# Weight blocks and caches stored as contiguous rows per partition, and the first four blocks held back for the latent

**Profiler page.** How to read it: one execution, slowest core, us unless ns; L and a number is a source line. 1 busy time by engine, 2 the same in 40 slices (tenths; PEclk the granted TensorE clock), 3 DMA queues, 4 the chain that set the end, 5 groups by cost and what they waited for, 6 DMA issues and landing times.

```text
span 3106.7 us, 41081 instructions; the slowest of 8 cores (3083.7 to 3106.7 us)
## 1 busy us (share of the span) xinstructions
PE 2908.3 (94%) x15468; PEld 1393.2 (45%) x15468; DVE 1290.7 (42%) x1952; ACT 998.4 (32%) x1707; POOL 289.5 (9%) x317
## 2 busy tenths in 40 slices
PE   3878899889999999999998998989999999999997
PEld 2334455544444444444444444544444444444443
DVE  2115633555540442443444345435540442443445
ACT  3035677444222220220226146344322220220223
POOL 1012420000001001001000000000001001001001
PEclk9778999999999999999999999989999999999999
DMA  9989866585948659758757995674946748647658
GB/s 203 153 126 141 133 103 110 82 149 132 120 64 111 77 69 107 76 78 115 88 75 169 157 160 95 109 164 139 113 57 92 82 56 92 77 67 87 76 69 123
DMA packets 362711, 333.71 MB, mean 107 GB/s; under 512 B 43478, under 2 KB 343302, under 8 KB 354582
## 3 DMA queue, kind: packets, MB, share of 16 engines
q0 software_dynamic: 331536, 263.48, 65.1%
q1 hardware_dynamic: 30982, 67.60, 7.0%
HBM read 533.68 MB, written 44.07 MB: 186 GB/s over the span
## 4 chain that ended last, share of the span: by engine, by line
PE 84%; DMA 4%; DVE 4%; ACT 3%; issue 2%; SPq 1%; POOL 0%; another core or an unknown queue 0%; DVEq 0%; ACTq 0%; POOLq 0%
PE PS L1225 39%; PE PS L1239 18%; PE PS L1052 8%; PE PS L1199 7%; PE PS L1049 3%; PE PS L1161 1%; PE PS L1179 1%; PE PS L961 1%; DMA M<-xs 1%; DMA M<-w_in 1%; DMA M<-w_mod 1%; PE PS L972 1%; DMA M<-xp 1%; DVE stats L1736 1%; SPq L2020 1%
## 5 line engine op out<-in xcount | busy, mean ns | idle before, releaser
L1225 PE MATMUL PS<-M 128*128 128x512 bf16 x5632 | 1220.3, 380 | 9.4 <-ACT M L1439 5.6
L1225 PEld LDWEIGHTS PS<-M 128*128 128x128 bf16 x5632 | 551.2, 98 | 676.3 <-issue 15.4
L1239 PE MATMUL PS<-M 128*128 128x512 bf16 x2816 | 614.9, 381 | 0.0
L1821 DVE SCALAR_TENSOR_TENSOR M<-PS,taps,M 128x1023 f32<-128x1023 f32 (+1 forms) x176 | 225.5, 1281 | 767.9 <-ACT M L1450 767.9
L1450 ACT ACTIVATE M<-PS,taps 128x1024 f32<-128x1024 f32 x176 | 211.6, 1204 | 936.0 <-PE PS L1225 936.0
L1239 PEld LDWEIGHTS PS<-M 128*128 128x128 bf16 x2816 | 275.9, 98 | 334.0 <-issue 7.2
L1052 PE MATMUL PS<-M 128*128 128x512 bf16 x1536 | 400.4, 392 | 7.3 <-ACT M L1349 3.8
L1824 DVE SCALAR_TENSOR_TENSOR M<-PS,taps,M 128x1023 f32<-128x1023 f32 (+1 forms) x176 | 225.5, 1281 | 18.7 <-DVE M L1821 0.5
L1199 PE MATMUL PS<-M 128*128 128x512 bf16 x1024 | 225.2, 381 | 1.6 <-ACT M L1407 0.8
L1841 DVE TENSOR_TENSOR M<-PS,M 128x512 f32<-128x512 f32 x192 | 126.9, 687 | 233.8 <-PE PS L1239 233.8
L1898 POOL DMA_DIRECT2D M<-w_up x96 | 109.7, 1150 | 1185.5 <-PE PS L1225 633.8
(11 more groups left out here) (185 smaller groups left out, 2093.2 us busy)
## 6 DMA issues: line engine op xcount, KB each, us to landing
M<-w_up POOLq DMA_DIRECT2D x80, 1024.0 KB, 17.4
M<-w_mod POOLq DMA_DIRECT2D x24, 2048.0 KB, 27.2
M<-w_down POOLq DMA_DIRECT2D x32, 1408.0 KB, 12.5
M<-w_in POOLq DMA_DIRECT2D x18, 2048.0 KB, 25.4
M<-xs SPq DMA_DIRECT2D x16, 1024.0 KB, 13.2
M<-w_out POOLq DMA_DIRECT2D x8, 2048.0 KB, 19.9
M<-xp SPq DMA_DIRECT2D x16, 1024.0 KB, 7.7
ys<-M SPq DMA_DIRECT2D x8, 1024.0 KB, 6.0
```

What stands on the lines that cost most here:

```text
L1225: m = e.matmul(out=bank(pb + tb), lhsT=W[:, c, hf * 256 + ci * 128:hf * 256 + (ci + 1) * 128], rhs=hT[:, c, tb * 512:(tb + 1) * 512], star ...
L1239: m = e.matmul(out=bank(b), lhsT=gT[:, k, t * 128:(t + 1) * 128], rhs=W[:, k, :], start=k == 0, stop=k == 10)
L1821: e.scalar_tensor_tensor(out=a3[:, :, 1:ln], in0=p3[:, :, 0:ln - 1], scalar=taps[:, 0, ch:ch + 1], in1=a3[:, :, 1:ln], op0=ALU.mult, op1=A ...
```

**Timings so far.**

| | before |
|---|---|
| device time, median of 3 | 3108.99 us (3102.43 to 3112.34) |
| profiled execution, its own time | 3108.2 us |
| span of its slowest core | 3106.7 us |
| spans of the 8 cores | 3083.7 to 3106.7 us |
| TensorE busy | 2908.3 us (94%) |
| mean granted TensorE clock, 8 cores | 0.966 to 0.980 |
| HBM read | 533.68 MB |
| last tile of the latent landed (chain of waits) | 43.2 us |
| TensorE busy, granted clock, 80 to 120 us | 28.43 of 40 us, 0.68 |
| TensorE busy, granted clock, 600 to 1000 us | 384.25 of 400 us, 0.99 |

**Computes.**

```python
sh1, sc1, ga1, sh2, sc2, ga2 = split(silu(cond) @ w_mod + b_mod, 6)     # w_mod 2048 x 12288
h = rms_norm(x, g_attn_pre) * (1 + sc1) + sh1
qa, ka, va, qb, kb, vb = project(h, w_in)                               # w_in 2048 x 4608
# group A: full attention (context) or 8 x 16 windows plus cached context keys (latent)
# group B: grouped queries, RMS-normed q and k, rotary and cached keys on the latent
x = x + ga1 * rms_norm(concat(oa, ob) @ w_out, g_attn_post)             # w_out 2048 x 2048
h = rms_norm(x, g_ffn_pre) * (1 + sc2) + sh2
u = depthwise_conv3(h @ w_up) + conv_b                                  # w_up 2048 x 11264
val, gate = split(u, 2)
x = x + ga2 * rms_norm((silu(gate) * val) @ w_down, g_ffn_post)         # w_down 5632 x 2048
```

**Patch.** The host stores each weight block and each cache half so that what one partition receives is one contiguous row, and the kernel fetches a block by one transfer of 128 such rows. An up-projection block, before two transfers (value and gate half), becomes one with one semaphore; each cache tensor, before two transfers a half, becomes one. The cast stays in the transfer. Blocks 0 to 3 of the plan (`c1_0`, `in1qA0`, `c1_1`, `c1_2`) are issued only after tile 1, 4, 6 and 7 of the latent has landed.

```diff
+X_FIRST = {0: 1, 1: 4, 2: 6, 3: 7}
...
-    w_mod = din("w_mod", (D, 6 * D)).ap()
+    w_mod = din("w_mod", (24, 128, 8192)).ap()
...
-    w_in = din("w_in", (D, 4608)).ap()
+    w_in = din("w_in", (9, 128, 8192)).ap()
...
-    w_up = din("w_up", (D, 2 * DFF)).ap()
+    w_up = din("w_up", (128, 44 * 4096)).ap()
...
-    w_down = din("w_down", (DFF, D)).ap()
+    w_down = din("w_down", (16, 128, 5632)).ap()
...
                 name, kind, arg, size, a, _ = p.w[i]
                 for o in ends:
                     q.wait_ge(*to(*o))
-                W, ws = w_view(name), w_sems(name)
-                if kind == "col":
-                    c0 = arg[0] * D + arg[1] * 512
-                    e.dma_start(out=W, in_=w_mod3[:, :, c0:c0 + 512]).then_inc(*dma_by(ws[0], name))
-                elif kind == "in":
-                    e.dma_start(out=W, in_=w_in3[:, :, IN_COL[arg]:IN_COL[arg] + 512]).then_inc(*dma_by(ws[0], name))
...
-                elif kind == "up":
-                    i0, n = arg
-                    for k, c0 in enumerate((i0 * 128, DFF + i0 * 128)):
-                        e.dma_start(out=W[:, :, 256 * k:256 * k + n * 128], in_=w_up3[:, :, c0:c0 + n * 128]).then_inc(*dma_by(ws[k], name))
...
+                if i in X_FIRST:
+                    t = X_FIRST[i]
+                    q.wait_ge(*to("x%d" % (t % len(N1_X[1])), (1, t)))
+                n = 4096 * arg[1] if kind == "up" else size * 512
+                e.dma_start(out=mb(a, n), in_=w_flat[kind](arg)).then_inc(*dma_by(w_sems(name)[0], name))
...
-                for ch in range(2):
-                    rows = slice(ch * 128, (ch + 1) * 128)
-                    e.dma_start(out=vA[:, ch, :, :], in_=cav[4 * half:4 * half + 4, rows, :].rearrange("h s d -> s h d")).then_inc(*dma_by("cv", (half, ch)))
-                    e.dma_start(out=mb(a + ch, 512).rearrange("p (h d) -> p h d", h=4),
-                                in_=cak[4 * half:4 * half + 4, rows, :].rearrange("h s d -> s h d")).then_inc(*dma_by("ck", (half, ch)))
+                e.dma_start(out=vA[:, 0:2, :, :], in_=cav[half].rearrange("s (c h d) -> s c h d", c=2, h=4)).then_inc(*dma_by("cv", half))
+                e.dma_start(out=mb(a, 1024), in_=cak[half]).then_inc(*dma_by("ck", half))
...
+def _blocks(w, n):
+    k, m = w.shape
+    return np.ascontiguousarray(w.reshape(k // 128, 128, m // n, n).transpose(2, 1, 0, 3).reshape(m // n, 128, k // 128 * n))
```

More of the change, by code:

```diff
@@ L734, in build_program @@
     cond = din("cond", (2, D))
[L735 to L738, removed]
-    w_mod = din("w_mod", (D, 6 * D)).ap()
+    cak = din("cak", (2, 128, 1024)).ap()
+    cav = din("cav", (2, 128, 1024)).ap()
+    cbk = din("cbk", (128, 512)).ap()
+    cbv = din("cbv", (128, 512)).ap()
+    w_mod = din("w_mod", (24, 128, 8192)).ap()
     bmodr = din("bmodr", (6, 128, 512)).ap()
@@ L746, in build_program @@
     g_kn = din("g_knorm", (1, 128))
-    w_out = din("w_out", (D, D)).ap()
-    w_up = din("w_up", (D, 2 * DFF)).ap()
+    w_out = din("w_out", (4, 128, 8192)).ap()
+    w_up = din("w_up", (128, 44 * 4096)).ap()
     conv_w = din("conv_w", (3, 2 * DFF)).ap()
     conv_b = din("conv_b", (1, 2 * DFF)).ap()
-    w_down = din("w_down", (DFF, D)).ap()
+    w_down = din("w_down", (16, 128, 5632)).ap()
     ident_d = din("ident", (128, 128)).ap()
@@ L855, in w_view @@
             _, kind, arg, size, a, _ = p.w[p.w_at[name]]
-            n = 2048 if kind == "mod" else 512
-            return mb(a, size * 512).rearrange("p (a b) -> p a b", b=n)
+            n = 2048 if kind == "mod" else 256 * arg[1] if kind == "up" else 512
+            return mb(a, 4096 * arg[1] if kind == "up" else size * 512).rearrange("p (a b) -> p a b", b=n)
         def w_sems(name):
             w = p.w[p.w_at[name]]
-            return ["w%d_%d" % (w[4], n) for n in range(2 if w[1] == "up" else 1)]
+            return ["w%d" % w[4]]
         def a_geom(key):
@@ L998, in ca @@
                     q.wait_ge(*to(*o))
-                q.wait_ge(*to("ck", (half, 1)))
+                q.wait_ge(*to("ck", half))
                 for ch in range(2):
@@ L1008, in cb @@
                     q.wait_ge(*to(*o))
-                q.wait_ge(*to("bk", 1))
+                q.wait_ge(*to("bk", 0))
                 for ch in range(2):
@@ L1137, in a_o @@
                     q.wait_ge(*to("q_out" if half else "in_out", (1, "vA%d" % half, 7)))
-                    q.wait_ge(*to("cv", (half, 1)))
+                    q.wait_ge(*to("cv", half))
                     out, pt = bank(5)[:, (s % 4) * 128:(s % 4 + 1) * 128], PTA1[i % 2]
@@ L1170, in b_o @@
                     if g:
-                        q.wait_ge(*to("bv", 1))
+                        q.wait_ge(*to("bv", 0))
                 q.wait_ge(*to("b_e", (g, i)))
@@ L1213, in up_mm @@
                 W = w_view(name)
-                for w in w_sems(name):
-                    q.wait_ge(*to(w, name))
+                nw = W.shape[2] // 2
+                q.wait_ge(*to(w_sems(name)[0], name))
                 for o in u:
@@ L1224, in up_mm @@
                     for tb in tbs:
-                        m = e.matmul(out=bank(pb + tb), lhsT=W[:, c, hf * 256 + ci * 128:hf * 256 + (ci + 1) * 128],
+                        m = e.matmul(out=bank(pb + tb), lhsT=W[:, c, hf * nw + ci * 128:hf * nw + (ci + 1) * 128],
                                      rhs=hT[:, c, tb * 512:(tb + 1) * 512], start=c == 0, stop=c == 15)
@@ L1870, in gpsimd_engine @@
             q = Seat(e)
[L1871 to L1875, removed]
+            w_flat = {"col": lambda arg: w_mod[arg[0] * 4 + arg[1]], "mod": lambda arg: w_mod[arg[0] * 4 + arg[1]],
+                      "in": lambda arg: w_in[IN_COL[arg] // 512], "out": lambda arg: w_out[arg],
+                      "up": lambda arg: w_up[:, arg[0] * 4096:(arg[0] + arg[1]) * 4096], "dn": lambda arg: w_down[arg[0] * 4 + arg[1]]}
             def setup():
@@ L1883, in w_load @@
                     q.wait_ge(*to(*o))
-                W, ws = w_view(name), w_sems(name)
-                if kind == "col":
-                    c0 = arg[0] * D + arg[1] * 512
-                    e.dma_start(out=W, in_=w_mod3[:, :, c0:c0 + 512]).then_inc(*dma_by(ws[0], name))
-                elif kind == "in":
-                    e.dma_start(out=W, in_=w_in3[:, :, IN_COL[arg]:IN_COL[arg] + 512]).then_inc(*dma_by(ws[0], name))
[L1890 to L1894, removed]
-                elif kind == "up":
-                    i0, n = arg
-                    for k, c0 in enumerate((i0 * 128, DFF + i0 * 128)):
-                        e.dma_start(out=W[:, :, 256 * k:256 * k + n * 128], in_=w_up3[:, :, c0:c0 + n * 128]).then_inc(*dma_by(ws[k], name))
-                else:
-                    qd, j = arg
-                    e.dma_start(out=W, in_=w_dn3[:, 11 * qd:11 * qd + 11, j * 512:(j + 1) * 512]).then_inc(*dma_by(ws[0], name))
+                if i in X_FIRST:
[3 more added lines that the diff above has]
+                e.dma_start(out=mb(a, n), in_=w_flat[kind](arg)).then_inc(*dma_by(w_sems(name)[0], name))
             def ca_load(half, a):
@@ L1915, in cb_load @@
                 q.wait_ge(*to("mc_full", (0, 2)))
[L1916 to L1920, removed]
+                e.dma_start(out=vBs[:, 0:2, :, 0:128], in_=cbv.rearrange("s (c h d) -> s c h d", c=2, h=2)).then_inc(*dma_by("bv", 0))
+                e.dma_start(out=mb(a, 512), in_=cbk).then_inc(*dma_by("bk", 0))
             def bias_load(half):
@@ L2113, in _bias_rows, with _w_mod, _w_up, _w_down @@
     return np.concatenate([np.pad(rows, ((0, 0), (0, 0), (0, 64))), np.pad(rows, ((0, 0), (0, 0), (64, 0)))])
+def _blocks(w, n):
+    k, m = w.shape
+    return np.ascontiguousarray(w.reshape(k // 128, 128, m // n, n).transpose(2, 1, 0, 3).reshape(m // n, 128, k // 128 * n))
+def _w_mod(w):
+    col = _blocks(w[:, 0:2 * D], 512)
+    row = w[:, 2 * D:].reshape(4, 4, 128, 4, D).transpose(3, 0, 2, 1, 4).reshape(16, 128, 8192)
+    return np.concatenate([col, row])
+def _w_up(w):
+    w5 = w.reshape(16, 128, 2, 44, 128)
+    out = []
+    for qd in range(4):
+        for c0, n in EG:
+            i0 = 11 * qd + c0
+            out.append(w5[:, :, :, i0:i0 + n, :].transpose(1, 0, 2, 3, 4).reshape(128, 4096 * n))
+    return np.concatenate(out, axis=1)
+def _w_down(w):
+    return np.ascontiguousarray(w.reshape(4, 11, 128, 4, 512).transpose(0, 3, 2, 1, 4).reshape(16, 128, 5632))
+def _cache(a):
+    h = a.shape[0]
+    return np.ascontiguousarray(a.reshape(h, 2, 128, 128).transpose(2, 1, 0, 3).reshape(128, h * 256))
 _PROG = {}
@@ L2130 @@
     shared = {
-        "w_mod": f(w_mod)[0], "bmodr": np.stack([_rows(bm[v * D:(v + 1) * D]) for v in range(6)]),
+        "w_mod": _w_mod(f(w_mod)[0]), "bmodr": np.stack([_rows(bm[v * D:(v + 1) * D]) for v in range(6)]),
         "gmodr": np.stack([_rows(f(a)[0]) for a in (g_attn_pre, g_attn_post, g_ffn_pre, g_ffn_post)]),
```

(10 more changed lines are left out.)

**Estimate beforehand.** TensorE (94% busy) was taken to bound most of the span, the transfers the opening. Minus 19 us there and minus 5 up to 320 us, caches 2 at most, made minus 24 us: 3085 us predicted, range 3055 to 3107.

**Effect.** The edit hardly moved the run time (-0.48%).

The changed kernel takes 3093.26 us (median of 17 runs) beside 3108.4 us for the kernel before in the same runs; the ratio is 0.9952, 95% interval 0.9936 to 0.9967. In a part of the executions of every kernel one die (cores 0 to 3, or 4 to 7) ran at a lower clock; ratios, times and rows from here on leave such executions, or that die of them, out.

What follows compares the result with a forecast made beforehand.

Steps and rivals of the forecast that it cites:

- The queue paces the opening: Opening, until 192.6 us: the full DMA queue of weight blocks, not TensorE, was said to set the pace.
- The forecast's sum, 178 us for 54.5 MB: Opening: eleven weight blocks (46.1 MB read) and eight latent tiles (8.4 MB) at 306 GB/s were to take 178 us.
- Short packets cost rate, estimated at 12%: Weight queue: one long row per partition was to recover the cost of short packets, taken as 12%.
- The cap of 19%: Weight queue: upper limit on the gain from longer packets, from 16.3 B/ns there against 19.4 on the other queue.
- 178 us of transfers become 159, minus 19 us: Opening: with the 12% taken, its transfers were to shrink from 178 to 159 us, a gain of 19 us.
- Another 5 us up to 320 us and 2 us from the caches: Behind 192 us: shorter module waits up to 320 us, minus 5 us; fewer cache transfers (4 instead of 8), 2 at most.
- Letting the latent go first counts for nothing: Opening: sending the latent's tiles first was to bring TensorE's start forward but move no bytes, so nothing was counted.
- Long packets crowding out the other queue: Opening: if long rows move no faster and crowd out small transfers, about 3118 us; slower was given 0.07.

**Why the kernel gained 15 us where 24 were forecast.**

The main cause: in the kernel before, TensorE waits for weights until the opening ends, at the first product of the value projection (`vA0`, 195.7 us on core 0). With one contiguous row per partition the packets of the weight queue are 16 times as long, and the queue writes 168 GB/s instead of 152. TensorE then waits for no block any more, and that product comes at 174.0 us. Some 12 to 13 of these 22 us hang on the length of the packets: with rows in the new place but cut into 2 KB runs the same product comes at 186.4 us. The gain needs the hold-back of the first four blocks. And 8 to 10 of the 22 us are given back between 1503 and 1870 us, where the context is normed and projected; about 5 of them because the same long packets delay the stores of the context's keys. The ratio is 0.9952.

- **The queue paces the opening (right for the kernel before).** When the kernel before got the hold-back alone, with short rows, the latent was there some 7 us sooner, the rate stayed at 150 GB/s, `vA0` started at 194 us and the kernel took 0.9991 of the time before (0.9978 to 1.0005). The forecast's sum, 178 us for 54.5 MB, is about 14 us short of the 192.6 us that it was to explain; bytes at the full rate leave that part open.
- **Short packets cost rate, estimated at 12% (right in size).** It was 10.5% on core 0 (168 to 152). With the blocks of the opening laid out the new way but cut into 2 KB runs, the rate was 154 to 161 GB/s, the waits for blocks came back, and the one time was 3102.88 us. So a part of the rate goes with the place of the rows and not with the packets. The cap of 19%, read from the time per packet, was no cap on that measure: by the same rows of the page after (48.9% of 16 engines, 23,856 packets) a packet carries 21.8 B read per ns, before 16.3, a third more, and the rate rose by a tenth.
- **178 us of transfers become 159, minus 19 us (size right, mechanism half).** At the measured 168 GB/s the same 54.5 MB of reads take 162 us, and `vA0` came 21.8 us sooner on core 0. But it no longer follows the queue: in the new kernel no wait of TensorE between 77 and 174 us ends on a transfer. What sets the point is the latent's last tile, normed at 62.8 us, plus 111 us of the chain of TensorE and VectorE behind it. That 19 and 21.8 lie so close is in part luck.
- **Another 5 us up to 320 us and 2 us from the caches (too large).** How far VectorE's instructions start ahead of the kernel before (the lead) grows from 21.7 us at 242 us to 23.5 at 355 us: 1.8 us, both together.
- **Letting the latent go first counts for nothing (the step that failed).** It was judged by bytes, and it is true for short rows: the kernel before with the hold-back alone gained nothing. With long rows it decides the sign: without the hold-back the changed kernel takes 3126 us, with it 3093. While five blocks of 16 KB packets are queued, a latent tile comes only every 15.6 us; the last is normed at 97 us, `vA0` starts at 211 us, and the kernel is 0.57% slower than before (0.35 to 0.80%). The Trainium skill ("DMA: Bandwidth & Descriptors", section "Queues, rings and completion order") says that a DMA engine takes its queues in turn and drains a whole packet of one before it goes to the next. The trace agrees, if the packets that the profile counts are these: between 34 and 80 us core 5 moved 382 packets of 16,384 B from the one queue and 381 of 8,192 B from the other. Even with the hold-back the last tile comes 15.7 us behind the one before it, since long blocks issued after earlier tiles are then in the queue; beside short rows the hold-back had it normed by 42 us.
- **Long packets crowding out the other queue (named only as the way to a slower kernel, and left out of the sum).** This is the term that is missing. Behind the context's projection blocks some stores of its keys land late: the slowest takes 25.1 us on core 0, before 16.6. ScalarE copies each projected tile into one of five staging places, which its store must free; it waits 14.5 us for them where it waited 2.2. With those nine blocks alone put back to short rows, the slowest store takes 15.6 us, the stretch of the context's projection takes 164.2 us where the changed kernel takes 168.8 and the kernel before 164.4, and the whole kernel 3083 us, 0.9915 of the time before (0.9887 to 0.9943). The whole kernel gained about 10 us by it, and only 5 of them are found in that stretch.

What stays open: how much of the rate belongs to the rows lying together in HBM (the cut rows gave 154 to 161 GB/s, between 152 and 168, and kept 9 of the 22 us), where no run tells whether the 64 B between their runs cost anything; why the stretch in which the context's tiles are normed takes 207 us in every kernel with long rows for its other blocks, and 204 with short ones; and where the other 5 us go that the short rows for the context's projection win.

**What to carry to other kernels.**

Here longer rows made the stream of weights faster, and transfers beside it on which an engine waited slower: whoever lengthens the packets of one queue should list the small transfers on the other that someone waits for, and either send them first, as the hold-back does with the latent, or keep the rows short in the stages where they run. An order of loads that was worth nothing with short packets decided the sign with long ones, so two parts of one change should be costed together as well as one by one. A lead won in the opening has to be followed to the end of the span before it is summed.

**What was not expected of the hardware.**

A transfer that casts fp32 to bf16 wrote 152 GB/s (304 GB/s read) on core 0 with 1,024 B per packet at a DMA share of 1.14, and 168 GB/s with 16,384 B at a share of 1.01, eight cores reading at once: sixteen times the length, and rows that lie together, were worth a tenth of the rate. The effect on the other queue was larger than on its own. The latent's tiles of 1 MB were normed every 4 us or so beside short packets (the last at 48 us), and came every 15.6 us beside long ones. Between 15 and 40 us of the kernel before, the cores moved 1.2 to 2.1 packets of 1,024 B per packet of 8,192 B of the latent; with long rows and no hold-back, between 34 and 80 us, it was one of 16,384 B for one of 8,192 B.
